# Threshold search by the interval's middle, and four conv taps per chunk moved from TensorE to VectorE

**Profiler page.** One profiled execution on the slowest core, in us unless ns is written; L12 is line 12 of the kernel. 1 busy time (PEld: TensorE's weight loads), 2 busy tenths in 40 slices (PEclk: granted clock), 3 DMA queues, 4 the chain that ended last, 5 costly groups with the idle time before them and its releaser, 6 DMA issues.

```text
span 188.9 us, 3241 instructions; the slowest of 8 cores (182.6 to 188.9 us)
## 1 busy us (share of the span) xinstructions
PE 166.1 (88%) x1196; PEld 134.3 (71%) x1196; DVE 125.3 (66%) x271; ACT 93.1 (49%) x208; POOL 69.1 (37%) x111
## 2 busy tenths in 40 slices
PE   0179999998999799999999999899998998999850
PEld 0048888996777689999999999746567445777610
DVE  1400429485623235998999999999999998866232
ACT  3040644742543244447967962227762955774120
POOL 2999700000400102227896999021876600000010
PEclk9999999986589859888899999999999999999995
DMA  6999999999999999991099943800000085000003
GB/s 128 273 325 305 338 329 318 374 329 335 357 330 354 335 357 323 350 341 55 3 258 252 313 180 111 338 0 2 0 0 3 0 312 243 0 3 0 0 0 113
DMA packets 6351, 37.72 MB, mean 200 GB/s; under 512 B 704, under 2 KB 832, under 8 KB 3904
## 3 DMA queue, kind: packets, MB, share of 16 engines
q1 hardware_dynamic: 6336, 37.52, 59.4%
HBM read 36.99 MB, written 0.52 MB: 199 GB/s over the span
## 4 chain that ended last, share of the span: by engine, by line
PE 48%; DVE 37%; ACT 4%; DMA 4%; issue 3%; DVEq 0%; POOLq 0%; POOL 0%; SPq 0%; ACTq 0%
DVE tie L1251 18%; PE psum L460 11%; PE psum L575 8%; PE psum L437 6%; DMA scale_w<-w_scale 4%; PE psum L786 4%; DVE small L1267 3%; DVE small L1265 3%; PE psum L776 3%; PE psum L755 3%; PE psum L518 2%; PE psum L452 2%; ACT sc L1033 2%; DVE sc L1313 2%; PE psum L627 2%
## 5 line engine op out<-in xcount | busy, mean ns | idle before, releaser
L460 PE MATMUL psum<-kvp,xt 128*128 128x192 f32 x128 | 25.2, 355 | 1.0 <-ACT kvp L835 1.0
L1407 POOL TENSOR_TENSOR yp<-yp,prod 128x256 f32<-128x256 f32 x32 | 24.1, 754 | 4.8 <-ACT prod L923 2.6
L460 PEld LDWEIGHTS psum<-kvp,xt 128*128 128x128 f32 x128 | 22.9, 207 | 2.6 <-ACT kvp L835 1.4
L575 PEld LDWEIGHTS psum<-h,ag_w 128*128 128x128 f32 x128 | 20.8, 219 | 0.4
L923 ACT ACTIVATE prod<-u,colt 128x128 f32<-128x128 f32 x64 | 20.1, 392 | 1.8 <-POOL yp L1407 1.1
L575 PE MATMUL psum<-h,ag_w 128*128 128x158 f32 x128 | 21.0, 332 | 0.0
L1251 DVE TENSOR_SCALAR_CACHE_REDUCE tie<-lower,small 128x1024 f16<-128x1024 uint16 x16 | 20.5, 1278 | 0.5
L1251 DVE TENSOR_SCALAR_CACHE_REDUCE tie<-upper,small 128x1024 f16<-128x1024 int16 x15 | 19.2, 1278 | 0.4
L1117 DVE TENSOR_TENSOR sqacc<-sqacc,sq 128x1024 f32<-128x1024 f32 x7 | 8.7, 1240 | 9.2 <-ACT sq L842 9.0
L1033 ACT ACTIVATE sc<-sc,small 128x1024 f32<-128x1024 f32 x8 | 9.2, 1149 | 7.8 <-DVE small L1315 7.7
L437 PE MATMUL psum<-scale_w,c_pad 128*32 128x256 f32 x64 | 5.1, 447 | 8.8 <-DMA scale_w<-w_scale 8.8
(11 more groups left out here) (210 smaller groups left out, 362.7 us busy)
## 6 DMA issues: line engine op xcount, KB each, us to landing
scale_w<-w_scale SPq DMA_DIRECT2D x4, 1024.0 KB, 15.1
xt<-x_t SPq DMA_DIRECT2D x8, 512.0 KB, 19.4
shift_w<-w_shift SPq DMA_DIRECT2D x4, 1024.0 KB, 25.7
ag_w<-w_ag SPq DMA_DIRECT2D x4, 1024.0 KB, 23.8
gate_w<-w_gate SPq DMA_DIRECT2D x8, 512.0 KB, 9.3
wo<-w_out SPq DMA_DIRECT2D x2, 2048.0 KB, 8.6
q_w<-w_q SPq DMA_DIRECT2D x1, 2048.0 KB, 28.6
gc_w<-w_gc SPq DMA_DIRECT2D x1, 2048.0 KB, 18.3
```

The costliest lines, as they stand in the source:

```text
L460: last = nc.tensor.matmul(psum[:, b // 2, (b % 2) * KV:(b % 2 + 1) * KV], xt[:, j, b * P:(b + 1) * P], kvp[:, j % 2, :], start=(j == 0 and ...
L575: ins = nc.tensor.matmul(psum[:, AG_BANK[b], 0:EXT], ag_w[:, b, k, :], h[:, k, :], start=(k == 0), stop=(k == KC - 1))
L1407: add = G.tensor_tensor(yp[:, cs, :], yp[:, cs, :], part, ALU.add)
```

**Timings so far.**

| | before |
|---|---|
| time, median of 3 runs (lowest, highest) | 189.73 us (189.19, 189.82) |
| profiled execution: time / span of the slowest core (core 5) | 190.68 us / 188.9 us |
| spans of the 8 cores | 182.6 to 188.9 us |
| busy, share of the span: PE / DVE / ACT / POOL | 88% / 66% / 49% / 37% |
| chain that ended last: PE / DVE | 48% / 37% |
| counts of the search in that chain (L1251) | 18% |
| `scalar_tensor_tensor` on 128x1024, float32 in and out (L1201, indexer) | 1.285 us |
| `scalar_tensor_tensor` on 128x1024, float32 and float16 in (L1295, selection) | 1.440 us |
| start to start of two independent 128x1 steps (L1274 at 111.62, L1275 at 111.68) | 0.06 us |
| 64 tap matmuls of 128x128 (L562, from 101.49) | 7.41 us |

**Task.**

```python
iscore = jnp.where(causal, einsum('bth,bths->bts', w_idx, relu(q_idx . k_idx)), NEG)
_, sel = lax.top_k(iscore, 256)
s = q . k[sel] * 64**-0.5 - slopes * dist          # 8 heads
y_att = (softmax(s) @ v[sel]) * silu(g_att)
u = a * sigmoid(g)                                  # 512 channels
y = depthwise_conv(u, w_dw, width=31) + b_dw
y = silu(layernorm(y)) @ w_pw2 + b_pw2
y_conv = y * silu(g_conv)
out = x + gate * rmsnorm(concat(y_att, y_conv) @ w_out)
```

**Patch.** Each round keeps the middle of the current interval, scaled to the digit's size, in place of a candidate. One small step that nobody waits for (`doubled`) runs ahead of the count, the count compares the scaled digit with the middle in a `scalar_tensor_tensor`, and one dependent step makes the next middle. TensorE takes 10 taps of each chunk in place of 14, and VectorE takes 4, one tap of all four chunks ahead of each of the rounds 20 to 23; the conv sum moves to round 24. The 8 diagonals that ScalarE made late are gone, and GpSimd makes 40 in place of 48. Three of the GLU products move from the rounds 3, 5 and 8 to 4, 7 and 10.

```diff
-PE_TAPS = 14
+PE_TAPS = 10
 OWN = 1
-POOL_STEPS = TAPS - PE_TAPS - OWN
+DVE_TAPS = 4
+POOL_STEPS = TAPS - PE_TAPS - OWN - DVE_TAPS
 DIAGS = CC * PE_TAPS
-EARLY_DIAGS = 48
-U_ROUND = {1: 0, 3: 1, 5: 2, 8: 3}
+U_ROUND = {1: 0, 4: 1, 7: 2, 10: 3}
-CONV_ROUND = 20
+TAP_ROUND = 20
+CONV_ROUND = TAP_ROUND + DVE_TAPS
...
-                if c == 1:
-                    for n in range(EARLY_DIAGS, DIAGS):
-                        chunk, k = diagonals[n]
-                        nc.scalar.activation(diagonal_of(n), ident, ACT.Copy, scale=col("w_dw", TAPS * chunk + k))\
-                            .then_inc(s_dgl, 1)
...
+            def conv_tap(n):
+
+                if n == 0:
+                    dve.wait_ge(s_dgu, 1)
+                k = TAPS - DVE_TAPS + n
+                for c in range(CC):
+                    ins = V.scalar_tensor_tensor(out=yc[:, c, :], in0=u[:, c, k:k + P], scalar=col("w_dw", TAPS * c + k),
+                                                 in1=psum[:, BANK_CONV, c * P:(c + 1) * P] if n == 0 else yc[:, c, :],
+                                                 op0=ALU.mult, op1=ALU.add)
+                link(ins)
+
             def conv_sum():
 
-                dve.wait_ge(s_dgu, 1)
                 dve.wait_ge(s_padd, 2 * POOL_STEPS)
-                V.tensor_tensor(yc[:], psum[:, BANK_CONV, :].rearrange("p (c t) -> p c t", c=CC), yp[:], ALU.add)\
-                    .then_inc(s_ysum, 1)
+                V.tensor_tensor(yc[:], yc[:], yp[:], ALU.add).then_inc(s_ysum, 1)
...
+                if TAP_ROUND <= r < CONV_ROUND:
+                    conv_tap(r - TAP_ROUND)
...
             def search_bit(digit, bit, out):
 
                 rounds[0] += 1
-                count(digit, cand)
-                link(V.tensor_scalar(step_up, cnt, wanted, float(1 << bit), ALU.is_ge, ALU.mult))
-                back = (1 << bit) / 2 if bit else 1
-                link(V.tensor_scalar(out, cand, step_up, float(-back), ALU.add, ALU.add))
+                between_counts()
+                V.tensor_scalar(doubled, middle, 2.0, -0.5 if bit else -1.0, ALU.mult, ALU.add)
+                link(V.scalar_tensor_tensor(out=tie[:], in0=digit, scalar=0.5 ** (bit + 1),
+                                            in1=middle.broadcast_to([P, T]), op0=ALU.mult, op1=ALU.is_ge, accum_out=cnt))
+                link(V.tensor_scalar(out, cnt, wanted, doubled, ALU.is_ge, ALU.add))
```

More of the change, by code:

```diff
@@ L121, in hybrid_block @@
         diag_k = at("diag_k", r4, [P, 16, P])
-        diag_i = at("diag_i", r4 + 8 * K, [P, DIAGS - EARLY_DIAGS, P])
         ki_hi = at("ki_hi", r4 + 8 * K, [P, T], F32R)
@@ L196, in hybrid_block @@
         cand, cnt, drop, wanted, sign, theta, signs, limit = (scratch(1) for _ in range(8))
-        found, step_up, tiny = (scratch(1) for _ in range(3))
+        found, doubled, tiny, middle = (scratch(1) for _ in range(4))
         mx, nb = scratch(2), scratch(2)
@@ L304, in hybrid_block @@
         s_dga = sem("diagonals_ready")
-        s_dgl = sem("late_diagonals_ready")
         s_dgu = sem("diagonals_used")
@@ L365, in diagonal_of @@
         def diagonal_of(n):
-            return diag_w[:, n, :] if n < 32 else diag_k[:, n - 32, :] if n < EARLY_DIAGS else diag_i[:, n - EARLY_DIAGS, :]
+            return diag_w[:, n, :] if n < 32 else diag_k[:, n - 32, :]
         def two(bank, n=T):
@@ L556, in conv_taps @@
                     for n in range(PE_TAPS * c, PE_TAPS * c + PE_TAPS):
[L557 to L560, removed]
+                        pe.wait_ge(s_dga, n + 1)
                         k = diagonals[n][1]
@@ L1238, in _, with between_counts @@
             rounds = [0]
-            def count(digit, at_least):
+            def between_counts():
                 r = rounds[0]
@@ L1250, in count @@
                     conv_gate()
-                link(V.tensor_scalar(tie[:], digit, at_least, None, ALU.is_ge, ALU.add, accum_out=cnt))
-            count(xs[:], 0.0)
+            between_counts()
+            link(V.tensor_scalar(tie[:], xs[:], 0.0, None, ALU.is_ge, ALU.add, accum_out=cnt))
             link(V.tensor_scalar(sign, cnt, float(TOPK), 2.0, ALU.is_ge, ALU.mult))
@@ L1256, in _ @@
             V.tensor_scalar(upper[:], xs[:].bitcast(BF16)[:, 1::2], sign, 0.0, ALU.mult, ALU.add)
-            V.memset(cand, float(1 << 14))
+            V.memset(middle, 0.5)
             link(V.tensor_scalar(wanted, sign, TOPK - (T + 1) / 2, (T + 1) / 2, ALU.mult, ALU.add))
@@ L1263, in search_bit @@
                 rounds[0] += 1
-                count(digit, cand)
-                link(V.tensor_scalar(step_up, cnt, wanted, float(1 << bit), ALU.is_ge, ALU.mult))
-                back = (1 << bit) / 2 if bit else 1
-                link(V.tensor_scalar(out, cand, step_up, float(-back), ALU.add, ALU.add))
+                between_counts()
+                V.tensor_scalar(doubled, middle, 2.0, -0.5 if bit else -1.0, ALU.mult, ALU.add)
+                link(V.scalar_tensor_tensor(out=tie[:], in0=digit, scalar=0.5 ** (bit + 1),
+                                            in1=middle.broadcast_to([P, T]), op0=ALU.mult, op1=ALU.is_ge, accum_out=cnt))
+                link(V.tensor_scalar(out, cnt, wanted, doubled, ALU.is_ge, ALU.add))
             for bit in range(14, -1, -1):
-                search_bit(upper_int, bit, cand)
+                search_bit(upper_int, bit, middle if bit else cand)
             link(V.tensor_scalar(tie[:], upper_int, cand, None, ALU.is_gt, ALU.add, accum_out=cnt))
@@ L1277, in _ @@
             link(V.tensor_tensor(wanted, wanted, tiny, ALU.add))
-            V.memset(cand, float(1 << 15))
+            V.memset(middle, 0.5)
             link(V.scalar_tensor_tensor(out=found, in0=found, scalar=float(np.finfo(np.float32).tiny), in1=found, op0=ALU.is_ge,
@@ L1283, in _ @@
             for bit in range(15, -1, -1):
-                search_bit(lower[:], bit, cand if bit else lower_bits)
+                search_bit(lower[:], bit, middle if bit else lower_bits)
             V.tensor_tensor(theta.bitcast(I32), lower_bits, found.bitcast(I32), ALU.bitwise_or).then_inc(s_theta, 1)
@@ L1376, in _ @@
             pool.wait_ge(s_cols_half, 1)
-            for n in range(EARLY_DIAGS):
+            for n in range(DIAGS):
                 c, k = diagonals[n]
```

**Estimate beforehand.** The prediction took the conv branch behind the later conv sum as the bound, making the earlier threshold worthless and passing the head loop on late: 189.7 + 4.7 = 194.4 us, range 190.8 to 198.5.

**Effect.** Slower: a run takes 9.0% more time than it did.

The changed kernel takes 206.83 us, median of 4 runs (206.13 to 206.97), against 189.56 us before (189.19 to 189.82): ratio 1.090, 95% interval 1.086 to 1.093. It is 17.3 us slower. The forecast had the direction and 4.7 us of it.

A forecast was written before the change was run, and what follows sets the result against it.

The forecast's parts named there:

- 4.7 us of it: At the head loop, passed on late: the forecast slowdown, added to 189.7 us to give 194.4 us.
- two paths nearly tie: Where the change acts, VectorE's serial search and TensorE's scores and conv branch, starting with VectorE's conv sum, run nearly equally long.
- The count as a two-operand instruction: VectorE's search count: 1.285 us for the same form in the indexer against 1.278 now, so held equal.
- Its one warning: VectorE's search count: a mixed-type count as dear as the 1.44 us selection step would add about 4 us.
- A round saves 0.185 us: VectorE's search: one dependent step of about 0.25 us goes, the doubling costs about 0.065; 31 rounds save 5.7 us.
- Sixteen taps of 128x128 for 3.8 us: Conv taps added to VectorE: about 0.2 us each plus 0.1 at each wait, 3.8 us in all.
- the 2 us forecast: End of VectorE's search: the threshold comes about 2 us earlier.
- The sum is 6.3 us later by its place: Conv sum on VectorE, moved from round 20 to 24: starts at about 128 us, not 121.57.
- TensorE had 1.4 us left to swallow: TensorE behind the conv sum: about 1.4 us of waiting left before it became the limit.
- The removed diagonals only become idle time: TensorE drops 16 diagonals of about 0.23 us but stands behind the conv sum, so it only idles.
- The strongest way to the other side, 187.8 us: Taps pipeline better, the later part catches up, the search's 2 us come through; faster by over 0.3% had chance 0.10.
- The total: Whole kernel: 189.7 + 4.7 = 194.4 us, range 190.8 to 198.5; slower had chance 0.85.

**Why the prediction was wrong.**

The change is 17.3 us slower (206.83 against 189.56 us). The main cause is that each count of the search now reads two operands in SBUF and so stops GpSimd's adds of tap products, and is stopped by GpSimd: the adds went from 754 to 1142 ns, and with the one-operand form of the count put back in the changed kernel they went back to 756 ns and 9.4 of 16.0 us came back (on the slowest of four cores of another chip: 203.2 us changed, 193.8 with the one-operand count, 187.2 before). The rest, 6.6 us, is the conv sum's later place in VectorE's order, in front of which TensorE waits.

**Where the change acts, two paths nearly tie, and the conv sum is the first link of the later one.** Right. From the sum to head 0's first transpose it took 33.5 us before, 35.0 to 35.4 after, and 33.7 to 34.1 with the one-operand count in the changed kernel, so lateness of the sum came through at least one for one. That the other path is close behind shows with the search changed alone: there the same way took 39.4 to 39.8 us and ran through the counts.

**The count as a two-operand instruction, held equal to the one-operand one.** This is the step that failed. The duration was right, even a little high (1.22 us where it runs alone, 1.278 before), and the price was elsewhere: the forecast took the instruction's own time from a row and put its effect on GpSimd, and GpSimd's on it, at nothing. Its one warning, a count as dear as another of 1.44 us, looked at the same row. The trace of the kernel before held a sign of it (start us, us): of its 32 adds, 727 ns in the median, one took 1587, and it began while VectorE ran an instruction with two 128x1024 operands in SBUF:

```profile
109.89 1.80 DVE L1272 SCALAR_TENSOR_TENSOR lower<-upper,small,xs 128x1024 uint16<-128x1024 int16 x1
...
110.69 1.59 POOL L1407 TENSOR_TENSOR yp<-yp,prod 128x256 f32<-128x256 f32 x1
```

The sum was forecast at about 128 us and came at 136.88; the distance from the search's first count to it is 62.3 us, and 53.1 with the one-operand count. Most of these 9.2 us can be read off the trace of the changed kernel: 5.6 us of waiting for q, because ScalarE waits for the adds before it copies q; 2.8 us for three lower counts that met GpSimd and took 1.64, 1.54 and 3.25 us instead of 1.22 ((1.64 + 1.54 + 3.25) - 3 x 1.22 = 2.8); 1.6 us for twelve taps at 482 instead of 346 ns; less up to 1.2 us, as the two-operand round is 0.02 to 0.05 us shorter than the one-operand one over 24 rounds. That makes 8.8 us or a little more. The Trainium skill states the rule in "SBUF — State Buffer", section "Who interferes with whom": a VectorE instruction with two SBUF inputs contends with a GpSimd instruction that reads SBUF, and one with at most one input outside the two-port modes does not. By that rule these counts and these adds collide and the old counts do not; the traces agree, 1164 ns for the adds with only the form of the count changed in the kernel before, and 754 to 756 ns in every kernel with the one-operand count.

**A round saves 0.185 us.** Right where nothing collides (rounds of 1.64 us, 1.82 before), and partly by luck: the count became 0.06 us shorter and the remaining dependent step 0.06 us longer (273 against 214 ns), which the forecast had neither of. With the one-operand count a round took 1.69 us. The gain was real and worthless: with the search changed alone the kernel was 12.3 us slower.

**Sixteen taps of 128x128 for 3.8 us.** Too small, and its own terms (16 x 0.2 and 4 x 0.1) give 3.6. Each took about 0.28 us, four of them 1.12 to 1.14 us where nothing collided, so about 4.5 us; with GpSimd running up to 2.78 us for four. With the shorter gain of a round this made the threshold no earlier, against the 2 us forecast: its first use came 67.4 us after the first count before (68.2 on the core that the forecast was read from), 68.7 with the one-operand count in the changed kernel, and 78.0 in the changed kernel.

**The sum is 6.3 us later by its place.** Right in kind, too small in size (its own terms, 10.3 less 3.7, give 6.6): with the one-operand count in the changed kernel the sum is 9.2 us later after the first count (53.1 against 43.9), 8.4 us against the 44.7 of the core that the forecast was read from. The rounds, 0.05 us longer than forecast, make 1.2 of the 2.1 us that are missing, the taps 0.7 us.

**TensorE had 1.4 us left to swallow.** The idle time was there, but the stretch behind the sum also grew by things that the forecast had left out. TensorE stood idle 24.6 us, its granted clock fell to the lower level of 1.2 GHz, and its first work behind the sum ran at that level: the 8 matmuls of the conv mean took 2.1 us against 1.2, the 32 of the gate partials 5.6 against 3.7. That is 2.8 us. In the same stretch two GpSimd steps of the conv branch took 2.10 and 2.59 us, against 1.27 and at most 1.06 us before. From the sum to the transpose it came to 1.5 to 1.9 us more; with the one-operand count, where the low clock cost 2.2 us, to 0.2 to 0.6 us. No run takes the clock apart from the wait, so how much of it comes through is not shown. The clock shows in the windows of the core after and of the one before, whose columns are the stretch, its length, the busy time of the five engines, the granted clock, the DMA share and GB/s:

```profile
113.00:137.00 24.00, 0.02 (x1) 0.00 (x0) 23.05 (x53) 8.55 (x23) 15.80 (x14) 0.57 0.02 9
138.00:146.00 8.00, 8.00 (x48) 3.55 (x47) 7.68 (x19) 1.56 (x4) 1.44 (x1) 0.65 0.01 2
146.00:165.00 19.00, 18.09 (x81) 12.31 (x82) 15.53 (x20) 12.60 (x30) 15.65 (x11) 1.00 0.00 0
```

```profile
121.00:127.00 6.00, 5.10 (x44) 2.27 (x42) 5.50 (x12) 1.99 (x4) 1.29 (x1) 1.00 0.19 78
```

**The removed diagonals only become idle time.** Right: TensorE is busy 8.3 us less and the kernel is slower. It was worse than idle, as the clock fell in the wait.

**The strongest way to the other side, 187.8 us.** It asked for cheap taps and a later part that catches up. Neither came: no kernel with the taps on VectorE shortened the distance from the sum to the transpose.

**The total.** 194.4 us was forecast. The changed kernel with the one-operand count took 195.82 us in its fastest run, inside the range of 190.8 to 198.5. So without the collision the number would have been close, but in part by luck: the sum came 2.1 us later than forecast and the 1.4 us of TensorE's waiting did not absorb anything, while in its trace the search began at 69.5 to 74.2 us, against 76.8 on the core that the forecast started from.

That earlier beginning is not the change's doing as far as the traces show. The slowest core's first count started at 74.6 us in the changed kernel and at 76.8 before, and on all cores of both traces it goes with the granted clock between 40 and 68 us: cores with a mean of 0.94 or more started it at 70.7 to 73.4 us, those with 0.76 to 0.82 at 74.5 to 76.8. The kernel before with only the form of the count changed, the same up to that point, started it at 69.5 to 74.6 us. Why the kernel before had the lower clock in that stretch is left open. It is why 17.5 us of lateness ahead of the sum and 0.9 us behind it became 16.2 us of span on the slowest core.

**What to carry to other kernels.**

Before a VectorE instruction gets a second SBUF operand, look at what GpSimd does in the same stretch: the instruction's own row doesn't show the price, GpSimd's row does, and whoever waits for GpSimd pays it. Here a second operand of 128x1, spread over 1024 columns, was enough. Work that goes into a serial chain delays everything that another engine takes from that chain later; find the handover whose lateness passes through (here the conv sum), and count the distance to it before counting what the chain gains.

**What the runs showed of the hardware.**

- A `scalar_tensor_tensor` count whose second input is a broadcast 128x1 column still holds up GpSimd's 128x256 adds: minimum 722 ns, maximum 1789 ns, mean 1142 to 1164, against 754 to 756 beside one-operand counts that write an accumulator.
- It works the other way as well: a two-operand count, 1.22 us alone, took 3.25 us when it started 0.18 us behind a GpSimd subtraction of 2.34 us.
- The two-operand count, alone, is 0.06 us shorter than the one-operand one (1.22 against 1.278 us), and a 128x1 step with two column operands is 0.06 us longer than one with a single column (273 against 214 ns).
- TensorE, idle for 24 us at a mean granted clock of 0.57 (0.50 from 118 us on), had the lower level for its first 6 us of work afterwards, until about 143.5 us, and full clock from 144 us on: 441 ns for a matmul of the conv mean, 288 before.
